# Summing c @ ada_w on VectorE inside the feed-forward loops instead of on TensorE between the mixing products

**Profile.** One profiled execution on the slowest core, in us unless ns is written; L12 is line 12 of the kernel. 1 busy time (PEld: TensorE's weight loads), 2 busy tenths in 40 slices (PEclk: granted clock), 3 DMA queues, 4 the chain that ended last, 5 costly groups with the idle time before them and its releaser, 6 DMA issues.

```text
span 1685.4 us, 25947 instructions
## 1 busy us (share of the span) xinstructions
PE 1537.0 (91%) x10264; PEld 1222.2 (73%) x10264; DVE 915.9 (54%) x1408; ACT 722.9 (43%) x1056; POOL 39.5 (2%) x95
## 2 busy tenths in 40 slices
PE   6999999899999999999599999979998959999996
PEld 6999987479998886777476655559788747665563
DVE  5554456655545555577653444364478775344434
ACT  5444344344444553353363444434355325344432
POOL 3200000000000000000100000000000010000000
PEclk9999999999999999999699999989999979999998
DMA  9555569855555448964169999975532425999994
GB/s 286 177 196 177 197 204 324 298 189 186 188 186 185 139 154 270 348 231 150 50 232 355 384 391 387 387 258 165 162 115 89 132 80 209 362 380 390 389 382 158
DMA packets 245842, 401.98 MB, mean 239 GB/s; under 512 B 6522, under 2 KB 151596, under 8 KB 245756
## 3 DMA queue, kind: packets, MB, share of 16 engines
q1 hardware_dynamic: 244792, 398.77, 68.8%
q10 hardware_dynamic: 372, 1.07, 0.2%
q0 software_dynamic: 592, 0.93, 0.2%
HBM read 399.70 MB, written 1.05 MB: 238 GB/s over the span
## 4 chain that ended last, share of the span: by engine, by line
PE 77%; DVE 12%; ACT 5%; DMA 3%; issue 3%; DVEq 0%; ACTq 0%; SPq 0%
PE bank L1333 15%; PE bank L1222 8%; PE bank L1406 8%; PE bank L1346 7%; PE bank L1418 7%; PE bank L1210 5%; PE bank L1234 5%; PE bank L1458 4%; PE bank L1447 4%; PE bank L1261 2%; DVE sb_w_lo L2118 2%; PE bank L1562 2%; DMA sb_ring<-in_w_up 2%; DMA sb_ring<-in_w_in 1%; DVE sb_w_lo L2052 1%
## 5 line engine op out<-in xcount | busy, mean ns | idle before, releaser
L2073 DVE TENSOR_TENSOR sb_w_lo<-sb_ring,sb_w_hi 128x1024 fp32r<-128x1024 f32 x128 | 151.2, 1223 | 160.0 <-ACT sb_w_hi L742 160.0
L1333 PE MATMUL bank<-sb_hT_hi,sb_w_hi 128*128 128x256 f32 x704 | 197.9, 281 | 2.6 <-DVE sb_w_lo L2061 2.1
L1333 PE MATMUL bank<-sb_hT_lo,sb_w_hi 128*128 128x256 f32 x704 | 198.9, 282 | 0.0
L1333 PE MATMUL bank<-sb_hT_hi,sb_w_lo 128*128 128x256 f32 x704 | 197.4, 280 | 0.0
L742 ACT ACTIVATE sb_w_hi<-sb_ring 128x1024 fp32r<-128x1024 f32 x128 | 128.5, 1052 | 135.8 <-PE bank L1333 121.9
L2118 DVE TENSOR_TENSOR sb_w_lo<-sb_ring,sb_moe_hi 128x1024 fp32r<-128x1024 f32 x144 | 168.7, 1221 | 25.6 <-ACT sb_moe_hi L793 23.8
L2052 DVE TENSOR_TENSOR sb_w_lo<-sb_ring,sb_proj_hi 128x1024 fp32r<-128x1024 f32 x100 | 117.9, 1221 | 90.3 <-ACT sb_proj_hi L722 90.3
L793 ACT ACTIVATE sb_moe_hi<-sb_ring 128x1024 fp32r<-128x1024 f32 x136 | 135.1, 1050 | 38.9 <-DMA sb_ring<-in_w_gate 35.0
L722 ACT ACTIVATE sb_proj_hi<-sb_ring 128x1024 fp32r<-128x1024 f32 x100 | 100.9, 1060 | 114.8 <-DMA sb_ring<-in_w_in 40.1
L1406 PE MATMUL bank<-sb_ring,sb_arena 128*64 128x256 f32 x1280 | 146.6, 382 | 0.5 <-DVE sb_by_slot L2142 0.5
L1333 PEld LDWEIGHTS bank<-sb_hT_hi,sb_w_hi 128*128 128x128 f32 x704 | 133.5, 190 | 4.2 <-DVE sb_w_lo L2061 2.5
(11 more groups left out here) (516 smaller groups left out, 2931.8 us busy)
## 6 DMA issues: line engine op xcount, KB each, us to landing
sb_ring<-in_w_up SPq DMA_DIRECT2D x64, 1024.0 KB, 8.1
sb_ring<-in_w_gate SPq DMA_DIRECT2D x64, 1024.0 KB, 8.3
sb_ring<-in_w_down SPq DMA_DIRECT2D x64, 1024.0 KB, 7.7
sb_ring<-in_ada_w SPq DMA_DIRECT2D x48, 1024.0 KB, 7.8
sb_ring<-in_w_in SPq DMA_DIRECT2D x46, 1024.0 KB, 5.5
sb_ring<-in_ffn_w_in SPq DMA_DIRECT2D x44, 1024.0 KB, 5.1
sb_ring<-in_ffn_w_out SPq DMA_DIRECT2D x22, 1024.0 KB, 4.9
sb_ring<-in_w_out SPq DMA_DIRECT2D x12, 1024.0 KB, 5.0
```

Source lines behind the costliest of these rows:

```text
L1333: ins = mm(bank[4 + 2 * p + b][:, jj * SEQ:(jj + 1) * SEQ], w[wp][:, k, jj * P:(jj + 1) * P], h_parts[hp][:, k, :], start=k == 0 and m == ...
L2073: ins = tt(w_lo[:, slot, c], ring[:, slot, c], w_hi[:, q % 2, c].bitcast(F32), ALU.subtract)
```

**Timings so far.**

| | before |
|---|---|
| time, median of 3 (lowest to highest) | 1687.74 us (1687.47 to 1692.11) |
| the profiled execution's own time | 1687.15 us |
| its span | 1685.4 us |
| TensorE busy | 1537.0 us, 91% of the span |
| VectorE busy | 915.9 us, 54% |
| ScalarE busy | 722.9 us, 43% |
| moved by DMA | 401.98 MB, mean 239 GB/s |

**Task.**

```python
c_act = jax.nn.silu(c)
for l in range(DEPTH_2):
    mod = c_act @ ada_w[l] + ada_b[l]        # [1, 1024] @ [1024, 6144]
    sh1, sc1, g1 = mod[:, None, 0:D], mod[:, None, D:2*D], mod[:, None, 2*D:3*D]
    sh2, sc2, g2 = mod[:, None, 3*D:4*D], mod[:, None, 4*D:5*D], mod[:, None, 5*D:6*D]
    h = rmsnorm(x, norm1_g[l]) * (1.0 + sc1) + sh1
    x = x + g1 * token_mix(h, ...)
    h = rmsnorm(x, norm2_g[l]) * (1.0 + sc2) + sh2
    x = x + g2 * grouped_moe(h, ...)
```

**Patch.** The slabs leave the ring. Per layer `ada_w` is cut in 6 groups of 1024 columns, and each group in 4 loads of two row blocks of 128 (1 MB, rows of 4 KB) into two buffers of their own. VectorE multiplies each row block with its column of `silu(c)` and adds it up in `ada_sum` (128 x 6144), 48 operations of 128x1024 per layer: layer 0 in ffn1, layer 1 in ffn2. Group 0 lies in step 2, two operations at each of four places; groups 1 to 4 in the loop, one operation at each of four places of a step; group 5 behind the loop, ahead of the last product and the last split. TensorE then adds up the partitions in 24 products per layer (`ada_sums`): for layer 0 ahead of the memory products, for layer 1 behind ffn2. Several semaphores are merged into one (`mix_step_dve`), which changes no order.

```diff
-        for n in range(8):
-            tile(f"w_in{n}", cols(a["w_in"][0], n * FB, FB))
-            ada_tiles(0, ADA_EACH[0] * n, ADA_EACH[0])
...
+        ada_sum = view(0, ADA)
+        ada_in = view(6144, 2, 2, ADA_COLS)
...
+                def ada_load(g, j, i=0):
+
+                    if isinstance(i, int) and g == 0 and j < 2:
+                        if layer:
+                            sp.wait_ge(s["x"], 4)
+                    else:
+                        sp.wait_ge(s["ada_sum"], KC * i + (ADA_OPS * layer + KC * g + 2 * j - 2))
+                    sp.dma_start(ada_in[:, j % 2], ada_w[:, 2 * j:2 * j + 2, bass.ds(ADA_COLS * (i + g), ADA_COLS)])\
+                        .then_inc(ada_full[j % 2], 16)
...
                 step(0, 0, True)
-                for c in range(1, j0):
-                    step(0, c)
+                step(0, 1)
+                ada_load(0, 0)
+                ada_load(0, 1)
+                step(0, 2)
+                ada_load(0, 2)
+                ada_load(0, 3)
                 with sp.Fori(0, turns) as i:
                     step(i, j0)
+                    ada_load(1, 0, i)
+                    ada_load(1, 1, i)
                     step(i, j0 + 1)
+                    ada_load(1, 2, i)
+                    ada_load(1, 3, i)
                 load(pos + 3 * n - 1, down(turns - 1, j0 + 1))
+                for j in range(ADA_TILES):
+                    ada_load(ADA_GROUPS - 1, j)
...
-            used(f"ada{ADA_SLABS - 1}.0")
+            act.wait_ge(s["ada_turned"], 1)
             A(ada_rows, bank[0][:, :], ACT.Copy).then_inc(s["ada_rows"], 1)
...
             ffn("ffn2", n1, n1)
+            act.wait_ge(s["ada_turned"], 3)
+            A(ada_rows, bank[7][:, :], ACT.Copy).then_inc(s["ada_rows"], 1)
...
+            def ada_sums(l, out):
+
+                pe.wait_ge(s["ada_sum"], ADA_OPS * (l + 1))
+                for n, (row, half) in enumerate((4 * q + r, half) for q in range(3) for half in range(2) for r in range(4)):
+                    g = 32 * (row % 4)
+                    m = 2 * row + half
+                    ins = mm(out[g:g + 32, half * FB:(half + 1) * FB], row_pick[:, 12 - row:44 - row], ada_sum[:, m * FB:(m + 1) * FB],
+                             start=n < 4, stop=n >= 16, skip_group_check=True)
+                ins.then_inc(s["ada_turned"], 1)
...
             pe.wait_ge(s["x"], 1)
+            ada_sums(0, bank[0])
             mem_product("mem_kv0", bank[1])
...
             ffn("ffn2", n1, n1, 2)
+            ada_sums(1, bank[7])
             pe.wait_ge(s["x"], 6)
+            ada_turn(1, bank[3])
...
+                def modulate(g, ks, i=0):
+
+                    out = ada_sum[:, bass.ds(ADA_COLS * (i + g), ADA_COLS)]
+                    for k in ks:
+                        j = k // 2
+                        if k % 2 == 0:
+                            v.wait_ge(ada_full[j % 2], 32 * i + 16 * (2 * ADA_GROUPS * layer + 2 * g + j // 2 + 1))
+                        w = ada_in[:, j % 2, k % 2, :]
+                        if k:
+                            v.wait_ge(s["ada_sum"], KC * i + (ADA_OPS * layer + KC * g + k))
+                            ins = stt(out, w, ccol[:, k:k + 1], out, M, AD)
+                        else:
+                            ins = ts(out, w, ccol[:, 0:1], None, M)
+                        ins.then_inc(s["ada_sum"], 1)
+
+                def step(i, c, meanwhile=lambda n: None):
                     q = ffn_pos(n, "gate", c)
                     split(i, q)
+                    meanwhile(0)
                     product(i, c - 1)
+                    meanwhile(1)
                     split(i, q + 1)
+                    meanwhile(2)
                     hidden(i, c - 1)
                     split(i, q + 2)
+                    meanwhile(3)
...
                 with v.Fori(0, turns) as i:
-                    step(i, j0)
-                    step(i, j0 + 1)
+                    step(i, j0, lambda m: modulate(1, (m,), i))
+                    step(i, j0 + 1, lambda m: modulate(1, (4 + m,), i))
+                modulate(ADA_GROUPS - 1, range(KC))
                 product(0, n - 1)
                 hidden(0, n - 1)
                 split(0, 3 * n - 1)
```

More of the change, by code:

```diff
@@ L49 @@
 ADA = 6 * D
[L50 to L53, removed]
+ADA_COLS = 1024
+ADA_GROUPS = ADA // ADA_COLS
+ADA_TILES = KC // 2
+ADA_OPS = KC * ADA_GROUPS
 ARENA = 27200
@@ L101, in build @@
         scol = sb("scol", [P, LAYERS, 2, KC])
-        cpick = sb("cpick", [P, 12 + 32 * KC])
+        ccol = sb("ccol", [P, KC])
+        row_pick = sb("row_pick", [P, 12 + 32])
         group_sum = sb("group_sum", [P, NE])
@@ L339, in build @@
             tile(f"mem_kv{n}", cols(a["mem_w_kv"][0], n * FB, FB))
-        def ada_tiles(l, n0, n):
-            for m in range(n0, n0 + n):
-                tile(f"ada{m}.{l}", cols(a["ada_w_2"][l], m * FB, FB))
         for n in range(8):
             tile(f"w_in{n}", cols(a["w_in"][0], n * FB, FB))
-            ada_tiles(0, ADA_EACH[0] * n, ADA_EACH[0])
-        for spot in range(5):
-            ada_tiles(0, ADA_SPOTS[spot], ADA_LATER[spot])
-        for spot, n in enumerate((2, 3, 0, 1)):
+        for n in (2, 3, 0, 1):
             tile(f"w_out{n}", rws(a["w_out"][0], n * FB, 2))
-            ada_tiles(0, ADA_SPOTS[5 + spot], ADA_LATER[5 + spot])
         dense("ffn2", a["ffn2_w_in"][0], a["ffn2_w_out"][0])
@@ L366, in build @@
                     gates(n)
-                if l == 0:
-                    ada_tiles(1, ADA_EACH[1] * n, ADA_EACH[1])
             for n in range(2):
@@ L388, in build @@
         tiles_used = sem("tiles_used")
+        ada_full = [sem(f"ada_full{n}") for n in range(2)]
         block = ctx.enter_context(nc.Block())
@@ L397, in slot_view @@
             return w[:, 0:KC * kind].rearrange("p (k n) -> p k n", k=KC)
-        STEPS_1 = 2 * (DFF // FB)
+        MIX_STEP = dict(lru_xb=1, qkn=2, qk_dve=3, mem_pT_out=4, lru_m2=5, mix_lru=6)
         SLOT_COUNTS = dict(
@@ L519, in _ @@
                 _, n, gate, up, down = entry
+                layer = ("ffn1", "ffn2").index(entry[0])
+                ada_w = a["ada_w_2"][layer].rearrange("(k p) n -> p k n", p=P)
+                def ada_load(g, j, i=0):
[6 more added lines that the diff above has]
+                        .then_inc(ada_full[j % 2], 16)
                 def step(i, c, first=False):
@@ L934, in _ @@
             act.wait_ge(s["zeroed"], 3)
-            A(cpick[:, 12:].rearrange("p (k n) -> p k n", n=32)[:, :, 0:1], col("c", 0, KC).unsqueeze(2), ACT.Silu).then_inc(s["csilu"], 1)
+            A(ccol[:, :], col("c", 0, KC), ACT.Silu).then_inc(s["csilu"], 1)
             n1 = DFF // FB
@@ L1009, in _ @@
             A(mixT[:, 6:8, :], PT_BANK[1][0][:, :].rearrange("p (a c) -> p a c", a=2), ACT.Copy).then_inc(s["mix_heads"], 1)
-            act.wait_ge(s["lru_m2"], 1)
+            act.wait_ge(s["mix_step_dve"], MIX_STEP["lru_m2"])
             A(lt[:, :, :], lt[:, :, :], ACT.Sqrt, scale=2.0).then_inc(s["lru_mult"], 1)
-            used(f"ada{ADA_SLABS - 1}.0")
+            act.wait_ge(s["ada_turned"], 1)
             A(ada_rows, bank[0][:, :], ACT.Copy).then_inc(s["ada_rows"], 1)
@@ L1119, in _ @@
                 ins.then_inc(s["pT_act"], 1)
-                if l == 0:
-                    used(f"ada{ADA_SLABS - 1}.1")
-                    A(ada_rows, bank[3][:, :], ACT.Copy).then_inc(s["ada_rows"], 1)
                 act.wait_ge(s["mla_pT"], 3 * l + 2)
@@ L1599, in _ @@
             turn(3)
[L1600 to L1608, removed]
             by_feature("w_in0", bank[3], hT_lo, turned=1)
-            ada_part(0)
             by_feature("w_in1", bank[4], hT_lo)
-            ada_part(1)
             by_feature("w_in2", bank[5], hT_lo)
-            ada_part(2)
             by_feature("w_in3", bank[6], hT_lo)
-            ada_part(3)
             by_token("w_in4", bank[7], hT_lo)
-            ada_part(4)
             pe.wait_ge(s["qk_in"], 1)
             by_token("w_in5", bank[1], hT_lo)
-            ada_part(5)
             pe.wait_ge(s["v_out"], 1)
             by_token("w_in6", bank[2], hT_lo)
-            ada_part(6)
             pe.wait_ge(s["xl"], 1)
             by_token("w_in7", bank[3], hT_lo)
-            ada_part(7)
             pe.wait_ge(s["small_loads"], SMALL_IN)
-            pe.wait_ge(s["lru_xb"], 1)
+            pe.wait_ge(s["mix_step_dve"], MIX_STEP["lru_xb"])
             pe.wait_ge(s["xl"], 2)
@@ L1639, in _ @@
             ins.then_inc(s["lru_gates"], 1)
-            ada_spot(0)
-            pe.wait_ge(s["qkn"], 1)
+            pe.wait_ge(s["mix_step_dve"], MIX_STEP["qkn"])
             pe.wait_ge(s["lru_ri"], 1)
@@ L1650, in _ @@
             ins.then_inc(s["qkT"], 1)
-            ada_spot(1)
             pe.wait_ge(s["qk_act"], 1)
-            pe.wait_ge(s["qk_dve"], 1)
+            pe.wait_ge(s["mix_step_dve"], MIX_STEP["qk_dve"])
             for att in range(2):
@@ L1664, in _ @@
                     ins.then_inc(s["att_s"], 1)
```

(51 more changed lines are left out.)

**After the run.** Slower: a run takes 0.74% more time than it did.

The changed kernel took 1703.08 us (median of 5 runs, 1697.42 to 1704.45) against 1687.80 us before (now also a median of 5). The medians are 15.3 us apart; the ratio, taken over all runs, is 1.0074, 95% interval 1.0052 to 1.0096, which is about 12 us slower (9 to 16). The profiled execution is the shortest of the five, 1697.42 us with a span of 1695.7 us, 10.3 us longer than the span before. All that follows on places and waits is read from these two traces; the few microseconds that other executions took on top are not in them.

A forecast was written before the change was run, and what follows sets the result against it. TensorE was taken to pace the feed-forwards, and a chain alternating between TensorE, VectorE, ScalarE and weight loads the mixing stages; 1687.7 - 41 (mixing) + 31 (tails, sums, crowded steps) = about 1678 us, range 1663 to 1696.

The forecast's parts named there:

- the gain in layer 0: Second block's layer 0, first projection to the turn before the experts: 253.5 us against layer 1's 225.6, 27.9 us to gain.
- the loop: Feed-forward loop: each step's 16.9 us of TensorE work, then 13.7 us of VectorE work, so the added operations should hide.
- splits late by 1.5 us in each of 16 steps of the loops: Slower case: loop operations push splits past TensorE's need, 24 us more, making 1702 us; chance of slower 0.2.
- the tails: Behind each feed-forward loop: 20 us of group 5, product and split; TensorE stalls 12 to 13 us, 25 together.
- One crowded step each: 1: One crowded step in each feed-forward was to cost 1 us.
- the first mixing: First block's mixing: ten slabs off the path, about 9.5 us, perhaps 4 more in attention and behind the last slab.
- the new sums over the partitions: Ahead of the memory products: ada_sums, 24 products in 48 instructions, adds 2.8 us.
- behind the second feed-forward: Behind ffn2: ScalarE waits for ada_sums before its norm, adding about 2 us.

**Why the prediction was wrong.**

The change was forecast to make the kernel about 10 us faster; it made it 12 us slower, by the interval 9 to 16.

**The main cause** is the last group of operations, placed on VectorE behind the loop but ahead of the last product and split of each feed-forward. TensorE stood 13.8 us at the end of both feed-forwards, its granted clock fell to the lower of its two levels (0.50), and the down product behind took 7.4 and 8.2 us instead of 5.6: 15.7 and 16.4 us lost, 32 of the roughly 49 us that the change costs in the trace, against some 39 us that it gains. With this group left out of the second feed-forward alone the kernel took 1687.0 us instead of 1703.1, the time of the kernel before; with the group kept but moved behind the last split it took 1687.3 us. This cost was forecast in the main (25 us); the term that was furthest off is the start of the loop, below.

**Right: the gain in layer 0.** It was read from the difference between two layers that run the same code, 27.9 us, and came out as 29.6, layer 0 and layer 1 then being equal to 0.1 us (layer 1 had itself become 1.7 us shorter). Other traces of the change have this stretch up to 6.9 us longer, at a lower granted clock (0.95 against 0.99), so the gain is no surer than that.

**Right: the loop.** 16.9 us of TensorE's work per step was expected to cover 13.7 us of VectorE's. It did: from the third down product to the last gate product 106.5 us after and 106.9 before, with VectorE's busy time up from 52.7 to 81.2 us. The one way to a slower time that was named, splits late by 1.5 us in each of 16 steps of the loops, did not occur; that its 1702 us is near the outcome is luck.

**Right in mechanism, too small: the tails, from the last gate product to the end of each feed-forward.** 12 to 13 us of standing each were forecast, 25 together, from two landings, five operations and about 4 us for product, rounding and split; the landings were sized right (5.2 and 5.1 us, forecast 5.1). 13.8 us each were seen, 32 together with what stands around them. Two things were missing in the sum. VectorE's product holds not only its own result but also ScalarE's high part of the last tile, since ScalarE takes both in order (1.05 us in the chain); from the product to the down product it took 4.8 us. And TensorE ran on at the lower clock after it had stood: 1.8 and 2.6 us more in the product behind. The Trainium skill's page "TensorE: Matmul & The Clock Gate" (The HAM clock gate) has the array throttled unless activity releases it; the trace agrees, the granted clock was 1.00 in the product ahead of the standing and 0.76 in the one behind it.

**The step that failed: "One crowded step each: 1", the start of the loop.** 1 us was forecast for the crowded step ahead of the loop in each feed-forward, and 8.5 and 4.5 us were lost up to TensorE's third down product (that of step 2, the last step ahead of the loop), 13.0 in all. The forecast priced VectorE's operations there and no landing. But the first group's two later loads wait in SyncE's queue for VectorE to free their buffers, with the weights of the next step behind them, which so go out 17.6 and 16.3 us later than before (the second counted from the turn ahead of the feed-forward); five megabytes then go out together, the loop's first load lands 11.7 and 10.7 us after its issue, and VectorE waits 5.0 and 3.6 us for it. Product, ScalarE's rounding, the next high part and its split all stand behind that operation. Of the 8.5 us in the first feed-forward 2.1 are lost one product earlier, to a split behind the memory rows and VectorE's new operations, 3.5 are TensorE's standing for the late split, and 2.9 are the product behind it, which took 8.6 us instead of 5.7 at a granted clock of 0.65. With two further buffers for the first group alone the kernel took 1692.5 us, about 10 us less. The trace of that run shows 7 of them at this place; the rest is within the spread of the runs. What remained there, 4.9 us in the first feed-forward, lies with VectorE's operations ahead of a split, by its place in the chain; this was not tested alone.

**Too large: the first mixing.** Of the 41 us to gain, 41 - 27.9, about 13 us, were forecast for it. The slabs between the products came back, but the attention between them did not: 39.1 us before and 39.3 us after, with TensorE's busy time down from 30.2 to 20.6 us. There the chain runs through VectorE and ScalarE, and the slabs had been filling TensorE's idle time. With 2.7 us for the new sums over the partitions, 8.0 us of net gain were left up to the second feed-forward.

**Slightly too small: behind the second feed-forward.** 2 us were forecast and 3.8 us seen: ScalarE copies the sums, which TensorE has to finish first, before it squares x for the norm. It stays with the group left out, 20.6 us against 16.8 before, so it is not part of the tail.

Against the 10 us forecast, the trace's terms are 11 us more at the start of the loops, 7 in the tails, 3 in the first mixing and 2 behind the second feed-forward, less 2 to 3 in layer 0 and the loops: 20 us, from 10 faster to 10 slower. (The prediction's added terms, 25, 2.8, about 2 and twice 1, make 31.8, where it writes 31.) With both places eased, the loads of the first group and the order of the last, the same work took 1676.6 us, 7 per mille less than the kernel before (0.9930, 0.9905 to 0.9954): the gain in the mixing stages is real, and was spent at the two ends of the loops. What stays open is the 5.7 us between the profiled execution and the median of the changed kernel; with the last group moved behind the last split, whose executions lie 15 us apart, the mean granted clock was 0.952 to 0.956 below 1687 us and 0.948 to 0.951 above 1694 us, so the clock goes with such differences, but no run shows what sets it.

**What to carry to other kernels.**

Here the work put into VectorE's idle time was free in the steady state of the loop (106.5 us against 106.9) and dear at its two ends (13 and 32 us): at the end nothing was left to cover it, and at the start its loads competed with the loop's own. So cost each end of a loop by the chain: what stands behind the added operation on its own engine, and behind that on the others. And look at what one queue issues in order: here the loads that waited for VectorE held the weights behind them for 16 to 18 us.

**What the runs showed of the hardware that was not expected.**

The loads of 1 MB in rows of 4 KB that the chain waits for at the tails landed in 5.0 to 5.3 us, no faster than the 1 MB loads of the feed-forward's weights before (5.1 us). Where three to five loads of 1 MB went out within 9 us ahead of such a load, the DMA engines were busy throughout (windows of the changed kernel, start of the loop in ffn1 and ffn2) and it took up to 11.8 us:

```profile
50.90:71.65 20.75, 18.78 (x137) 17.51 (x135) 15.64 (x15) 8.45 (x9) 3.13 (x7) 1.00 0.99 345
404.30:424.20 19.90, 18.89 (x135) 17.45 (x134) 15.51 (x15) 7.04 (x8) 0.00 (x0) 1.00 0.97 344
```

They moved 344 to 345 GB/s over these 20 us, and 308 to 317 GB/s in the loop, so little was left there for making up a late start.
